# One transpose for both key blocks in a sliding-window attention, and attention values stored in natural token order

## The diff under test

In the last attention, VectorE no longer scales the probabilities; it adds the previous block's into the own block's square and signals ScalarE, which scales the 128x128 squares by the reciprocal denominators, behind its exponentials. TensorE transposes one square for each of the four heads and blocks of an item, alternately into the two halves of a PSUM tensor. VectorE, ahead of its work on the scores, writes the two parts of the transposed square to SBUF by multiplying it with the causal mask and with its complement, in place of ScalarE's copy. In the first attention, the values are computed from token rows in natural order for all three groups, and the stride is taken when they are loaded from DRAM, in two transfers.

```diff
--- before.py
+++ after.py
@@ -253,6 +253,7 @@
         scaled_s = at("scaled_product2", 92, [P, 2, HALF])
         den2 = stat[:, 352:368].rearrange("p (b x) -> p b x", b=2)
         alibi = at("alibi_tile", 88, [P, 2, 2, 256])
+        later = at("later_keys", 25.5, [P, P])
         yshi = [at(f"swa_y_hi{i}", kb, [P, T], F32R) for i, kb in enumerate((192, 196, 96, 100, 104, 120, 108, 124))]
         yslo = at("swa_y_lo", 32, [P, QP, T], F32R)
         x3_stage = [at(f"x3_stage{n}", (92, 94, 204, 88, 90, 26)[n] if n < 6 else 48 + 2 * (n - 6), [P, HALF]) for n in range(16)]
@@ -267,7 +268,7 @@
         x2_d = nc.dram_tensor("x2_scratch", (P, KT, T), F32).ap()
         gates_d = nc.dram_tensor("gates_scratch", (P, 2 * KT, T), F32).ap()
         x3_d = nc.dram_tensor("x3_scratch", (T, D), F32).ap()
-        v1_d = nc.dram_tensor("values_scratch", (PAIRS, GROUPS, P, 8, P), F32).ap()
+        v1_d = nc.dram_tensor("values_scratch", (PAIRS, GROUPS, T, P), F32).ap()
         v_d = nc.dram_tensor("mlp_v_scratch", (16, P, 8, P), F32).ap()
         y_d = nc.dram_tensor("mlp_y_scratch", (16, P, T), F32).ap()
 
@@ -404,7 +405,7 @@
 
         V_GROUPS = [((0, 0), (1, 0)), ((2, 0), (3, 0)), ((0, 1), (1, 1)), ((2, 1), (3, 1))] + [((i, 0), (i, 1)) for i in range(4, V_PLAIN)]
         V_OUT = (("x_again_v_out0", 16 * KT), ("oa_in_v_out1", 16 * PAIRS), ("oa_out_v_out2", 16 * (PAIRS - 1)), ("gate_out_v_out3", 32 * 16))
-        BIAS_LOADS, UP_LOADS, C_LOADS, T_HIGHS = 32 * PAIRS * GROUPS // 2, 32, 32, 20
+        BIAS_LOADS, UP_LOADS, C_LOADS, T_HIGHS = 48 * PAIRS * GROUPS // 2, 32, 32, 20
         LOADED = (80, 80, 80, 80, 64, 64, 64, 64)
         RELOADED = (112, 112, 112, 112, 96, 96, 96, 80)
         Y_ORDER = (0, 1, 2, 3, 4, 5, 6, 7, 12, 13, 14, 15, 8, 9, 10, 11)
@@ -482,14 +483,6 @@
         oa_slots = {14 * p + 32: p for p in range(LAST)}
         tiles_before = {qk_unit(*divmod(n, 7)): gi for gi in range(PAIRS * GROUPS) for n in [7 * (gi // 3) + (3, 5, 8)[gi % 3] - (gi == 0)]}
         value_banks = (G[0][:], G[1][:], S2[:, 0:HALF], S2[:, HALF:], PT2[:, 0:HALF], PT2[:, HALF:], PV[:], MB[:])
-
-        def tokens(ap, g, n):
-
-            if g == 0:
-                return ap[:, n * P:n * P + P]
-            r = STRIDE[g]
-            res, part = n // (8 // r), n % (8 // r)
-            return ap.rearrange("p (l r) -> p r l", r=r)[:, res, part * P:part * P + P]
 
         def v_block(n):
 
@@ -697,7 +690,18 @@
                         sp.wait_ge(E("pv_full"), 4 * (gi - 1))
                     for n in range(8):
                         sp.wait_ge(E(f"load_{n}"), 16 * (min(gi, 2) + 2))
-                    sp.dma_start(vrows[:, gi % 2, :, :], v1_d[gi // 3, gi % 3]).then_inc(bias_in[gi % 2], 16)
+                    values = v1_d[gi // 3, gi % 3]
+                    for part in range(2):
+                        if gi % 3 == 1:
+                            dst = vrows[:, gi % 2, part:8:2, :]
+                            src = values[HALF * part:HALF * part + HALF, :].rearrange("(j r) c -> j r c", r=4)
+                        elif gi % 3 == 2:
+                            dst = vrows[:, gi % 2, 4 * part:4 * part + 4, :]
+                            src = values.rearrange("(j r) c -> j r c", r=8)[:, 4 * part:4 * part + 4, :]
+                        else:
+                            dst = vrows[:, gi % 2, 4 * part:4 * part + 4, :]
+                            src = values[HALF * part:HALF * part + HALF, :].rearrange("(n j) c -> j n c", n=4)
+                        sp.dma_start(dst, src).then_inc(bias_in[gi % 2], 16)
                     sp.dma_start(bias_t[:, gi % 2, :, :], d["bias_tiles"][gi]).then_inc(bias_in[gi % 2], 16)
             for n in range(8):
                 sp.wait_ge(E("row_done"), n + 1)
@@ -847,7 +851,7 @@
                     elif kp == 0 and n == 2:
                         pe.wait_ge(E("h1_lo"), 16)
                     for k in range(2):
-                        high, low = tokens(h1hi[:, 2 * kp + k, :], g, n), tokens(h1lo[:, 2 * kp + k, :], g, n)
+                        high, low = h1hi[:, 2 * kp + k, n * P:n * P + P], h1lo[:, 2 * kp + k, n * P:n * P + P]
                         pe.matmul(value_banks[n], high, w_high[:, k, :], start=kp == 0 and k == 0, stop=False)
                         pe.matmul(value_banks[n], high, w_low[:, k, :], start=False, stop=False)
                         m = pe.matmul(value_banks[n], low, w_high[:, k, :], start=False, stop=kp == 3 and k == 1)
@@ -883,7 +887,7 @@
                 if c > 0:
                     pe.wait_ge(E("pt_done"), c)
                 gi = 3 * p + g
-                pe.wait_ge(bias_in[gi % 2], 32 * (gi // 2 + 1))
+                pe.wait_ge(bias_in[gi % 2], 48 * (gi // 2 + 1))
                 for i, hh, ti in quad:
                     for b in key_blocks(g, 2 * t + ti):
                         m = pe.transpose(PT2[:, i * 256 + b * P:i * 256 + b * P + P], prob[:, i, b * P:b * P + P], ident)
@@ -1471,12 +1475,11 @@
                 m.then_inc(E("s_full"), 1)
 
             def transposes2(c):
-                t = c % 4
+
                 pe.wait_ge(E("pn_done"), c + 1)
-                pe.wait_ge(E("pt_done"), len(quads) + c)
-                for x, hh, ti in quad:
-                    for b in key_blocks2(2 * t + ti):
-                        m = pe.transpose(PT2[:, x * 256 + b * P:x * 256 + b * P + P], pr2[:, c % 2, x, b * P:b * P + P], ident)
+                pe.wait_ge(E("pt_done"), len(quads) + max(c - 1, 0))
+                for x in range(4):
+                    m = pe.transpose(PT2[:, HALF * (c % 2) + x * P:HALF * (c % 2) + x * P + P], pr2[:, c % 2, x, P:256], ident)
                 m.then_inc(E("pt_full"), 1)
 
             def weighted2(c):
@@ -1602,7 +1605,7 @@
                 p, g, t = quads[c]
                 gi = 3 * p + g
                 dve.wait_ge(E("s_full"), c + 1)
-                dve.wait_ge(bias_in[gi % 2], 32 * (gi // 2 + 1))
+                dve.wait_ge(bias_in[gi % 2], 48 * (gi // 2 + 1))
                 if c > 0:
                     dve.wait_ge(E("exp_done"), c)
                 if c % 12 == 0 and p > 0:
@@ -2322,11 +2325,20 @@
                 den, es = den2[:, c % 2, 0:4], den2[:, c % 2, 4:8]
                 V(v.tensor_tensor(den, den, es, ALU.add))
                 V(v.reciprocal(den, den))
-                todo = runs((1, 0) if t == 0 else (0, 0))
-                for j, (sl, b0) in enumerate(todo):
-                    rden = den[:, sl].unsqueeze(2)
-                    V(v.tensor_tensor(pr2[:, c % 2, sl, b0 * P:256], pr2[:, c % 2, sl, b0 * P:256], rden.to_broadcast([P, 4 // len(todo), 256 - b0 * P]), ALU.mult),
-                      E("pn_done") if j == len(todo) - 1 else None)
+                with_prev = slice(1, 4, 2) if t == 0 else slice(0, 4)
+                own, prev = pr2[:, c % 2, :, P:256], pr2[:, c % 2, :, 0:P]
+                V(v.tensor_tensor(own[:, with_prev], own[:, with_prev], prev[:, with_prev], ALU.add), E("w_rows"))
+
+            def parted2(c):
+
+                t = c % 4
+                with_prev = slice(1, 4, 2) if t == 0 else slice(0, 4)
+                dve.wait_ge(E("pt_full"), len(quads) + c + 1)
+                dve.wait_ge(E("pv_full"), len(quads) + c)
+                both = PT2[:, HALF * (c % 2):HALF * (c % 2) + HALF].rearrange("p (x q) -> p x q", x=4)
+                n_prev = 2 if t == 0 else 4
+                V(v.tensor_tensor(pts2[:, :, P:256], both, causal.unsqueeze(1).to_broadcast([P, 4, P]), ALU.mult))
+                V(v.tensor_tensor(pts2[:, with_prev, 0:P], both[:, with_prev], later[:].unsqueeze(1).to_broadcast([P, n_prev, P]), ALU.mult), E("pt_done"))
 
             def gated2(c):
                 i, t = c // 4, c % 4
@@ -2339,6 +2351,7 @@
 
             for k in range(KT):
                 dve.wait_ge(E(f"load_{k}"), RELOADED[k] + 32)
+            V(v.tensor_scalar(later[:], causal, -1.0, 1.0, ALU.mult, ALU.add))
             for s in range(S_SLOTS + 1):
                 c = s - 3
                 if s % 4 == 0 and s // 4 < QP:
@@ -2346,6 +2359,8 @@
                     for hh in range(2):
                         slope = 2.0 ** (-8.0 * (2 * i + hh + 1) / 16)
                         V(v.tensor_scalar(alibi[:, i % 2, hh, :], far, -slope, None, ALU.mult))
+                if 0 <= c - 2 < 4 * QP:
+                    parted2(c - 2)
                 if 0 <= c < 4 * QP:
                     biased2(c)
                 if 0 <= c - 1 < 4 * QP:
@@ -2523,7 +2538,7 @@
                 if g:
                     act.wait_ge(E(f"load_{n}"), 16 + 16 * g)
                 A(a.activation(v_stage[n][:], value_banks[n].rearrange("p (x c) -> p x c", x=PAIRS), ACT.Copy), E("v_rows"))
-                act.dma_start(v1_d[:, g, :, n, :].rearrange("x p c -> p x c"), v_stage[n][:]).then_inc(E(f"load_{n}"), 16)
+                act.dma_start(v1_d[:, g, n * P:n * P + P, :].rearrange("x p c -> p x c"), v_stage[n][:]).then_inc(E(f"load_{n}"), 16)
 
             for s in range(A_END):
```

(19 more changed lines are left out.)

## The computation

```python
# first attention: the keys of a query are gathered by stride, then a band over blocks of 128
def to_blocks(t):
    t = t.reshape(B, L, dilation, H, Dh).transpose(0, 2, 3, 1, 4)
    ...
# last attention: 128 queries against the previous and the own block of 128 keys
dist = BLOCK + r - c                       # r: query 0..127, c: key 0..255
in_window = (dist >= 0) & (dist < WINDOW)  # WINDOW = BLOCK = 128
logits = einsum('btkgd,bskd->bkgts', qb, kb) + alibi
logits = where(valid, logits, -inf)
m = maximum(max(logits, axis=-1), sink)
p = exp(logits - m[..., None])
denom = sum(p, axis=-1) + exp(sink - m)
o = einsum('bkgts,bskd->btkgd', p, vb) / denom
```

## Baseline

| | us |
|---|---|
| median of 3 runs | 2566.8 |
| lowest, highest | 2566.61, 2568.02 |
| the profiled execution: its own time | 2567.19 |
| the profiled execution: span | 2565.4 |
| busy in the span: TensorE matmul | 2513.4 (98%) |
| weight load | 2049.0 (80%) |
| VectorE | 1349.4 (53%) |
| ScalarE | 1051.0 (41%) |
| GpSimd | 1133.9 (44%) |

### Its profile

How to read it: one execution, slowest core, us unless ns; L and a number is a source line. 1 busy time by engine, 2 the same in 40 slices (tenths; PEclk the granted TensorE clock), 3 DMA queues, 4 the chain that set the end, 5 groups by cost and what they waited for, 6 DMA issues and landing times.

```text
span 2565.4 us, 41780 instructions
## 1 busy us (share of the span) xinstructions
PE 2513.4 (98%) x15936; PEld 2049.0 (80%) x15936; DVE 1349.4 (53%) x2575; ACT 1051.0 (41%) x2032; POOL 1133.9 (44%) x1390
## 2 busy tenths in 40 slices
PE   7999999999999999999999999999999999999999
PEld 6997777878777777777788887788888888777787
DVE  3002254445866657576541677766667007477733
ACT  4115556566433333232112453555554115455521
POOL 3332222223423233231356635677777455455452
PEclk9999999999999999999999999999999999999999
DMA  4241111211201111011432323233335115110132
GB/s 142 83 131 46 58 59 54 66 58 43 74 18 54 37 36 51 19 61 67 165 127 62 111 93 109 95 105 108 100 99 189 42 50 150 48 34 26 33 115 83
DMA packets 226566, 198.95 MB, mean 78 GB/s; under 512 B 7104, under 2 KB 193856, under 8 KB 225856
## 3 DMA queue, kind: packets, MB, share of 16 engines
q1 hardware_dynamic: 180928, 120.60, 15.4%
q10 hardware_dynamic: 45440, 75.68, 8.2%
HBM read 150.64 MB, written 45.61 MB: 77 GB/s over the span
## 4 chain that ended last, share of the span: by engine, by line
PE 84%; DVE 8%; ACT 4%; POOL 1%; issue 1%; DMA 0%; ACTq 0%; SPq 0%; DVEq 0%; POOLq 0%
PE gemm L804 14%; PE gemm L806 14%; PE gemm L805 14%; PE gemm L1265 5%; PE gemm L1267 5%; PE gemm L1266 5%; PE scores L876 2%; PE weighted L904 1%; PE scores L1469 1%; PE weighted L1493 1%; PE probs_t L889 1%; PE scores L1343 1%; PE probs_t L1136 1%; PE probs_t L1479 1%; PE scores L1040 1%
## 5 line engine op out<-in xcount | busy, mean ns | idle before, releaser
L754 POOL CAST w_hi<-w_raw 128x512 fp32r<-128x512 f32 x264 | 189.6, 718 | 1180.6 <-PE gemm L806 1036.8
L756 POOL TENSOR_TENSOR w_lo<-w_raw,w_hi 128x256 fp32r<-128x256 f32 x528 | 441.7, 837 | 41.7
L804 PE MATMUL gemm<-h_hi,w_hi 128*128 128x512 f32 x1072 | 448.9, 419 | 1.3 <-DVE h_lo L1961 1.3
L806 PE MATMUL gemm<-h_hi,w_lo 128*128 128x512 f32 x1072 | 420.2, 392 | 0.0
L805 PE MATMUL gemm<-h_lo,w_hi 128*128 128x512 f32 x1072 | 418.8, 391 | 0.0
L1614 DVE CUSTOM_DVE_ANT_0 neg_logits<-scores,bias_tile 128x128 f32<-128x128 f32 (+1 forms) x192 | 67.6, 352 | 344.7 <-PE scores L876 339.4
L804 PEld LDWEIGHTS gemm<-h_hi,w_hi 128*128 128x128 f32 x1072 | 202.1, 189 | 48.5 <-issue 14.2
L806 PEld LDWEIGHTS gemm<-h_hi,w_lo 128*128 128x128 f32 x1072 | 201.2, 188 | 44.1
L805 PEld LDWEIGHTS gemm<-h_lo,w_hi 128*128 128x128 f32 x1072 | 202.4, 189 | 32.5 <-issue 1.7
L804 PE MATMUL gemm<-xn_hi,w_hi 128*128 128x512 f32 x288 | 117.7, 409 | 1.9 <-DVE xn_lo L2232 1.7
L2472 ACT ACTIVATE prob<-neg_logits,row_max 128x128 f32<-128x128 f32 (+1 forms) x192 | 86.8, 452 | 76.7 <-DVE row_max L1614 72.0
(11 more groups left out here) (636 smaller groups left out, 6195.6 us busy)
## 6 DMA issues: line engine op xcount, KB each, us to landing
w_raw<-in_w_in SPq DMA_DIRECT2D x73, 512.0 KB, 3.9
w_raw<-in_a_w_in SPq DMA_DIRECT2D x28, 512.0 KB, 3.9
w_raw_b<-in_a_w_in SPq DMA_DIRECT2D x20, 512.0 KB, 4.8
gates_scratch<-o_f ACTq DMA_DIRECT2D x32, 256.0 KB, 2.0
merge_gates<-gates_scratch ACTq DMA_DIRECT2D x4, 2048.0 KB, 9.9
mlp_v_scratch<-v_piece ACTq DMA_DIRECT2D x32, 256.0 KB, 2.0
mlp_v<-mlp_v_scratch ACTq DMA_DIRECT2D x16, 512.0 KB, 4.1
w_raw<-in_a_w_out SPq DMA_DIRECT2D x16, 512.0 KB, 3.4
```

Source lines behind the costliest of these rows:

```text
L754: Q(pool.tensor_copy(weight_part(u, 0, ks), raw[:, s, ks, :]))
L756: Q(pool.tensor_tensor(weight_part(u, 1, ks), raw[:, s, ks, :], weight_part(u, 0, ks).bitcast(F32), ALU.subtract), E("w_split") if ks.stop ...
L804: pe.matmul(dst, w_high, hi(k, h), start=first, stop=False)
L806: m = pe.matmul(dst, w_low, hi(k, h), start=False, stop=last)
```

## A guess before measuring

A closed chain through TensorE, VectorE and ScalarE was to bound the last attention, at 9.85 us a slot against 7.68. Plus 65 us, less 2 and 5.5, was given as net +58 us: 2626 us, range 2606 to 2650.

## Measured

| | before | after |
|---|---|---|
| median, us | 2567.4 (4 runs) | 2650.2 (2647.8 to 2653.7, 4 runs) |
| profiled execution, its span | 2565.4 | 2647.2 |
| mean granted clock over the span | 0.997 | 0.988 |
| slot of the last attention, us | 7.68 | 10.38 |

The account below looks back on a forecast made before the run.

Parts of the forecast that it names:

- The chain: a full slot of 10.1 us, 9.85 in the mean: Last attention: transposes, weighted values, masks, scores to exponentials, scaling and handovers close a 10.1 us loop; missing blocks make it 9.85.
- ScalarE's scaling: taken as 1.45 us: Last attention's chain: four 128x128 copies on ScalarE, estimated at 0.36 us each, 1.45 us in the sum.
- the handovers: Last attention's chain: passing work between engines, put at 0.25 us of the 10.1 us slot.
- the 0.25 us taken off the mean for items with missing blocks: Last attention: the quarter of slots with missing blocks brings the mean slot from 10.1 to 9.85 us.
- TensorE's clock was taken as full throughout: Last attention: TensorE works 7.2 us and idles 2.7 us in each slot; the sum has no clock term.
- Thirty slots stretched, and 2 us gained in the few outside: Last attention: thirty slots at +2.17 us cost 65 us; the few slots outside gain 2 us.
- A gain of 5.5 us in the values stage: First attention's values: without dilated weight loads, matmuls issue faster in two groups of 192, about 5.5 us gained.
- The way to the other side, 2547 us with TensorE full: Last attention: chain overlaps matmuls more and TensorE stays full, saving 14.3 and 5.5 us: 2547 us; faster given 0.05.
- the 14.3 us of transposes saved on TensorE: Last attention: the change drops 112 transposes of about 0.13 us on TensorE, 14.3 us in all.

## Afterwards

### Why the forecast had the cause right and the size too small

The change about halves the transposes of the last attention and lets ScalarE scale the probabilities (squares of 128x128); it also reads the first attention's tokens in natural order. The forecast was slower, 2626 us in a range of 2606 to 2650. The measured time is 2650.2 us, against 2567.4 before: the direction and the chain that makes the loss held, the size did not. The forecast's own terms (65 us lost, 2 and 5.5 gained) add up to 2624 and not 2626.

**The main cause of the measured outcome.** ScalarE's scaling of one work item (four squares) stands behind its exponentials of the next. These wait for VectorE's work on the scores; that stands behind VectorE's two products with the masks, which write the transposed squares to SBUF; and the products wait for the transposes and the weighted sums at the head of the slot. So the next transposes wait for a closed chain: transposes 0.6, weighted sums 0.9 to 1.1, masks 1.4, scores on VectorE 2.1, exponentials 3.2, scaling 1.7 us, about 10.0 in all, where TensorE's own work of a slot is 7.2 us (the 7.68 of before, less three or four transposes of 0.13). A slot took 10.38 us in the mean, with a part of it from the clock (below), and TensorE waited 31 times, 74.4 us, for the scaling. With the two jobs of ScalarE exchanged and nothing else changed, the kernel took 2585.7 us; with the scaling given to VectorE, 2565.0 us.

**The chain: a full slot of 10.1 us, 9.85 in the mean.** Nearly held, at full clock. At full clock nearly all slots of the changed kernel took 9.8 to 10.3 us. With TensorE's idle time filled by matmuls that nothing reads, the clock stayed at 0.99 and the mean slot was 9.98 us. One term was too small, ScalarE's scaling: taken as 1.45 us from the 0.31 of its two-column operations, it took 1.70, four operations of 0.40 that each start when the one before has ended. The Trainium skill, "ScalarE: Activation LUTs", section "What ACT_TABLE_LOAD costs", gives an ACTIVATE 186 ns + 0.833 ns a column, and about 93 ns more for a pointer operand. For 128 columns with a scale by pointer that is an estimate of 386 ns; the trace agrees, at 401. That is 0.25 us more; the handovers, and the 0.25 us taken off the mean for items with missing blocks, were not measured apart. Together 0.13 us a slot was missing in the mean (9.98 against 9.85), 4 us in all.

**The step that failed: TensorE's clock was taken as full throughout.** TensorE's idle stretches of 2 to 3 us in each slot were in the forecast, but its sum has no term for what they do to the clock. In the changed kernel the granted clock over the last attention was 0.94 in the mean: in some slots it was at the lower of its two levels (1.2 of 2.4 GHz) for a while after such a stretch. TensorE's transposes and weighted sums lie on the chain, and its scores too when they come late, so the chain grew. One such slot in the timeline of the changed kernel:

```profile
2300.90 0.66 PE L1482 MATMUL probs_t<-consts_sb,prob 128*128 128x128 f32 x4 [2.50 <-ACT prob L3162]
2301.48 1.13 PE L1496 MATMUL weighted<-prob_t,v_rows 128*64 128x128 f32 x16
2302.54 2.08 PE L1473 MATMUL scores<-k_dup,q_t 64*128 64x256 f32 x8
...
2304.77 0.48 DVE L2318 CUSTOM_DVE_ANT_0 neg_logits<-scores,alibi_tile,params 128x256 f32<-128x256 f32 x1 [0.86 <-PE scores L1473]
```

The eight score matmuls took 2.08 us, against 1.13 in the slot at full clock that follows, and VectorE waited 0.86 us for them. This slot was 10.98 us long (2300.90 to 2311.88), at a mean clock of 0.84, the next, at full clock, 10.05. Nine of the 31 slots took 10.6 to 11.6 us, the other 22 took 10.0 in the mean. The mean slot was 10.38 us instead of 9.98, which over 31 slots is 12.4 us; with the idle time filled, the kernel took 14.6 us less (2635.7) in spite of 248 more matmuls, and no slot took over 10.4. The Trainium skill, "TensorE: Matmul & The Clock Gate", section "Part 1: The HAM clock gate", says that a clock gate lets the array run at half rate when it has been idle and at full rate when it has been busy; the kernel with the idle time filled agrees. All slots had a like idle stretch and only some lost the clock; which of them do is not settled by these runs.

**Thirty slots stretched, and 2 us gained in the few outside.** 31 intervals were stretched, and outside nothing was gained: the first transposes already waited 2.3 us for the scaling, and behind the last ones both kernels took 105.7 us. For the slots the sum closes: forecast 65 us, plus 12.4 for the clock, 4 for the longer mean chain and 2.2 for the one slot more, is 83.6; measured 83.8. Outside the slots, 7.5 us were to be gained (2, and 5.5 in the values stage), and the first transposes came only 2.0 us earlier. So 5.5 us of the miss of 24 lie there.

**A gain of 5.5 us in the values stage.** Nearly: with the values in natural order and nothing else changed, the kernel took 2562.6 us, against 2567.0 for the kernel before beside it, 4.4 us less (ratio 0.9983, 0.9974 to 0.9992). The stage's last matmul started 5.1 us earlier in the changed kernel (175.5 against 180.6 us). The stationary loads take 188 ns there in all groups, where they took 310 with a stride of 4 and 330 with a stride of 8 floats; 188 is under the 227 ns from one matmul's start to the next, and with the longer loads the matmuls started every 235 and 246 ns. No large wait is new in the first attention with the 512-byte pieces of the new loads from DRAM. About a microsecond is lost on the way and not traced to one wait: TensorE's waits for one tile (o_lo) grew from 0.7 to 2.0 us, those for another (merge_gates) fell from 2.3 to 1.3.

**The way to the other side, 2547 us with TensorE full.** It did not come. Nor did it with the chain cut by giving the scaling to VectorE: the slots were then 7.77 us, no shorter than the 7.68 of before, VectorE was busy 88% of the time, and TensorE waited 13.9 us for its results. Most of the 14.3 us of transposes saved on TensorE was paid on VectorE, which has the masks and the addition beside the scaling there. Whether the 2547 us can be had with the scaling left on ScalarE and the chain cut another way, for example by one more slot between exponentials and scaling, was not tried.

### What to carry to other kernels

When work is moved to an idle engine, don't ask whether the engine has time but what stands ahead of it in that engine's queue, and follow that back: if it reaches the engine that waits for the moved work, the loop's length and not any engine's load is the time of a slot. ScalarE was busy 48% of the time over these slots (143.8 of 300 us), and yet its queue set the pace. Exchanging the two jobs in a queue is a cheap first trial: here it took back 64.5 of 83 us. And when a forecast has TensorE idle for a few us in every slot, add something for its clock: what it does next may run at half rate, on the very chain that made it idle. Here that was so in some of the slots and made 12.4 us.

### What the runs showed of the hardware

- More work can make a kernel faster: 248 matmuls of 128x512 in idle time (about 56 us of TensorE) brought 14.6 us, with a granted clock of 0.99 instead of 0.94 over the last attention.
- A stationary load with a stride of 4 or 8 floats takes 310 or 330 ns instead of 188 and lengthens the time from one matmul's start to the next from 227 to 235 or 246 ns, so most of it is hidden. The Trainium skill, "SBUF — State Buffer", section "Door 1: The DMA port swizzle", speaks of 16-byte lines and a penalty for each access to a new one; the step from 188 to 310 ns at 4 floats, which are 16 bytes, agrees, and here it goes on a little, to 330, at 8.
- A scaling of 128x128 on ScalarE costs 0.40 us and four in a row 1.70, where VectorE does all four squares in one operation of 0.69 to 1.12 us (median 0.98).
